# A gated-delta stage: decode moved by a step, start and end reordered, weights requested early

### Which function is being tuned?

```python
def _delta_chunk_step(S, inp):                 # prompt, chunks of 64 tokens
    ...
    T = lax.linalg.triangular_solve(eye + M, eye, left_side=True, lower=True)
    u = jnp.einsum('bhij,bhje->bhie', T, v * beta[..., None])
    w = jnp.einsum('bhij,bhjd->bhid', T, kb * jnp.exp(G)[..., None])
    v_new = u - jnp.einsum('bhcd,bhde->bhce', w, S)
    ...
def step(S, inp):                              # decode, one token per sequence
    S = S * jnp.exp(gt)[..., None, None]
    err = vt - jnp.einsum('bhk,bhkv->bhv', kt, S)
    S = S + jnp.einsum('bhk,bhv->bhkv', kt, err * bt[..., None])
    return S, jnp.einsum('bhk,bhkv->bhv', qt, S)
...
o_a = rmsnorm(o_a, onorm_a) * jax.nn.silu(za)  # 4 heads of 128
```

### What was edited?

- GpSimd forms the first tile's `gtri` ahead of the memsets and the requests. `wfl` is requested behind it; the memsets of the state, the requests of `wlr` and `wv0` and the memset of `lrbT` go into step -1.
- The decode of sequence b is done in step b (0 to 15), no longer in step b+1.
- The decode output is formed inside step 16: its products behind the first chunk's `vn`, its middle part behind the second chunk's `vn`, the norm and the write behind the step's own output norm.
- `wv1`, `wza` and `wrb` are requested in step 15 of the delta stage, once the last reads of the keys and values on TensorE are done; their memory is laid out ahead of that stage.

```diff
         def pool_delta():
-            pool.memset(S[:, :, :].rearrange("p h c -> p (h c)"), 0.0)
-            pool.memset(Sbf[:, :, :].rearrange("p h c -> p (h c)"), 0.0).then_inc(g_zero, 1)
-            pool.dma_start(out=wfl[:, :, :], in_=w_in_blk(QB, 512)).then_inc(ld_fl, 16)
-            pool.dma_start(out=wlr[:, :, :], in_=w_in_blk(LRB, 16)).then_inc(ld_lr, 16)
-            pool.dma_start(out=wv0[:, :, :], in_=w_in_blk(VB, 512)).then_inc(ld_v0, 16)
-            pool.memset(lrbT[:, :], 1.0).then_inc(g_lr, 1)
...
             for step in range(-2, 17):
-                Q, F, b = step + 1, step + 2, step - 1
+                Q, F, b = step + 1, step + 2, step
                 if F < 17:
                     gtri_of(F)
+                if step == -2:
+                    pool.dma_start(out=wfl[:, :, :], in_=w_in_blk(QB, 512)).then_inc(ld_fl, 16)
+                if step == -1:
+                    pool.memset(S[:, :, :].rearrange("p h c -> p (h c)"), 0.0)
+                    pool.memset(Sbf[:, :, :].rearrange("p h c -> p (h c)"), 0.0).then_inc(g_zero, 1)
                 if 0 <= Q < 17:
                     qg_of(Q)
-                if b >= 0:
+                if 0 <= b < 16:
                     dec_state(b)
                 if F < 17:
                     masks(F)
-                if b >= 0:
+                if step == 15:
+                    pool.wait_ge(p_kk, 17)
+                    pool.wait_ge(p_kq, 17)
+                    pool.wait_ge(p_kv, 17)
+                    pool.dma_start(out=wv1[:, :, :], in_=w_in_blk(VB + 512, 512)).then_inc(ld_v1, 16)
+                    pool.dma_start(out=wza[:, :, :], in_=w_in_blk(ZA, 512)).then_inc(ld_za, 16)
+                    pool.dma_start(out=wrb[:, :, :], in_=w_in_blk(RB, 1024)).then_inc(ld_rb, 16)
+                if 0 <= b < 16:
                     dec_diag(b)
                 if F < 17:
                     P0_of(F)
-                if b >= 0:
+                if step == -1:
+                    pool.dma_start(out=wlr[:, :, :], in_=w_in_blk(LRB, 16)).then_inc(ld_lr, 16)
+                    pool.dma_start(out=wv0[:, :, :], in_=w_in_blk(VB, 512)).then_inc(ld_v0, 16)
+                    pool.memset(lrbT[:, :], 1.0).then_inc(g_lr, 1)
+                if 0 <= b < 16:
                     dec_sum(b)
...
         def pe_G(t):
-                pe.wait_ge(d_dt, min(t - 3, 16))
+                pe.wait_ge(d_dt, min(t - 2, 16))
...
         def pe_dec_ks(b):
-            pe.wait_ge(a_eG, min(b + 4, 17))
-            pe.wait_ge(d_tm, min(b + 4, 17))
+            pe.wait_ge(a_eG, min(b + 3, 17))
+            pe.wait_ge(d_tm, min(b + 3, 17))
...
         def pe_delta():
                 if rec:
                     pe_kvo(R, 0)
+                if R == 16:
+                    pe.wait_ge(d_df, 3)
+                    pe.wait_ge(d_dt, 16)
+                    mm(PB[0][:, 0:64], ones_f[:, :], fin[:, 0:64]).then_inc(p_df, 1)
...
-            pe_oT(16)
-            pe.wait_ge(d_df, 3)
-            pe.wait_ge(d_dt, 16)
-            mm(PB[0][:, 0:64], ones_f[:, :], fin[:, 0:64]).then_inc(p_df, 1)
             pe.wait_ge(d_df, 6)
             mm(PB[0][:, 64:128], ones_f[:, :], fin[:, 0:64]).then_inc(p_df, 1)
+            pe_oT(16)
...
         def act_delta():
-            act_oT(16)
             act.wait_ge(p_df, 2)
             af(fin[:, 64:128], PB[0][:, 64:128], AF.Ln, scale=1.0 / 128, bias=eps_col[:, 0:1]).then_inc(a_df, 1)
             act.wait_ge(a_df, 1)
             af(fin[:, 64:128], fin[:, 64:128], AF.Exp, scale=-0.5).then_inc(a_df, 1)
+            act_oT(16)
...
         def dve_delta():
-            dve.wait_ge(g_zero, 1)
             for step in range(-2, 17):
+                if step == -1:
+                    dve.wait_ge(g_zero, 1)
                 if rec:
                     dve_vn(R, 0)
+                if R == 16:
+                    dve_dec_products()
...
                 if two:
                     dve_vn(R, 1)
+                if R == 16:
+                    dve_dec_output()
...
         def pool_gla():
-            pool.dma_start(out=wv[1][:, :, :], in_=w_in_blk(VB + 512, 512)).then_inc(ld_v1, 16)
-            pool.dma_start(out=wza[:, :, :], in_=w_in_blk(ZA, 512)).then_inc(ld_za, 16)
-            pool.dma_start(out=wrb[:, :, :], in_=w_in_blk(RB, 1024)).then_inc(ld_rb, 16)
             pool.memset(Sb[:, :, :].rearrange("p h c -> p (h c)"), 0.0)
```

More of the change, by code:

```diff
@@ L697, in build @@
         ld_lr, ld_v0, g_lr, ld_gk = sem("ld_lr"), sem("ld_v0"), sem("g_lr"), sem("ld_gk")
+        m_steps = sb.top
+        sb.top = m_top
+        wv1, wza = sb("wv1", [128, 8, 512], BF16), sb("wza", [128, 8, 512], BF16)
+        wrb = sb("wrb", [128, 8, 1024], BF16)
+        m_wb = sb.top
+        sb.top = m_steps
+        ld_v1, ld_za, ld_rb = (nc.alloc_semaphore(name=x) for x in "ld_v1 ld_za ld_rb".split())
         def nsq(t):
@@ L1005, in pe_delta @@
             for step in range(-2, 17):
-                R, Q, F, b = step, step + 1, step + 2, step - 1
-                rec, inv, first, dec = R >= 0, 0 <= Q < 17, F < 17, b >= 0
+                R, Q, F, b = step, step + 1, step + 2, step
+                rec, inv, first, dec = R >= 0, 0 <= Q < 17, F < 17, 0 <= b < 16
                 two = rec and len(chunks(R)) == 2
@@ L1285, in dve_dec_dt, with dve_dec_products, dve_dec_output @@
             tt(dtmp[:, :, :], heads(0), bc(decq[:, 4:8, b], 128), ALU.mult).then_inc(d_dt, 1)
+        hb4 = lambda t: t.rearrange("p (h b) -> p h b", h=4)
+        def dve_dec_products():
+            tt(hb4(fin[:, 0:64]), decq[:, 0:4, :], decq[:, 4:8, :], ALU.mult).then_inc(d_df, 1)
+            tt(hb4(odec[:, :]), ksq[:, :, :, 0].rearrange("p b h -> p h b"), hb4(dbc[:, 0:64]), ALU.mult)
+        def dve_dec_output():
+            dve.wait_ge(p_df, 1)
+            tt(hb4(fin[:, 64:128]), derr[:, :, :].rearrange("p b h -> p h b"), hb4(PB[0][:, 0:64]), ALU.mult).then_inc(d_df, 1)
+            dve.wait_ge(d_df, 4)
+            tt(odec[:, :], odec[:, :], fin[:, 64:128], ALU.add).then_inc(d_df, 1)
+            dve.wait_ge(d_df, 5)
+            tt(fin[:, 0:64], odec[:, :], odec[:, :], ALU.mult).then_inc(d_df, 1)
         def dve_delta():
-            dve.wait_ge(g_zero, 1)
             for step in range(-2, 17):
-                R, Q, F, b = step, step + 1, step + 2, step - 1
-                rec, inv, first, dec = R >= 0, 0 <= Q < 17, F < 17, b >= 0
+                R, Q, F, b = step, step + 1, step + 2, step
+                rec, inv, first, dec = R >= 0, 0 <= Q < 17, F < 17, 0 <= b < 16
                 two = rec and len(chunks(R)) == 2
+                if step == -1:
+                    dve.wait_ge(g_zero, 1)
                 if rec:
                     dve_vn(R, 0)
+                if R == 16:
+                    dve_dec_products()
                 if inv:
@@ L1330, in dve_delta @@
                     dve_on(R)
[L1332 to L1340, removed]
             dve.wait_ge(a_df, 2)
@@ L1358, in build @@
         wld, wcount, st_out, n_out = [sem("wld%d" % i) for i in range(3)], [0, 0, 0], sem("st_out"), [0]
[L1364 to L1368, removed]
+        sb.top = m_wb
+        wv = [wv0, wv1]
         ltok = [sb("ltok%d" % i, [128, 512], F32) for i in range(2)]
@@ L1406, in build @@
         b_vb, b_tm, b_Sg, b_Sn, b_qs, b_od, b_gq, b_fi, b_pf = (sem(x) for x in "b_vb b_tm b_Sg b_Sn b_qs b_od b_gq b_fi b_pf".split())
-        ld_v1, ld_za, ld_rb = sem("ld_v1"), sem("ld_za"), sem("ld_rb")
         f_p, f_e, f_w, f_l, f_s, f_o, v_a, v_d = (sem(x) for x in "f_p f_e f_w f_l f_s f_o v_a v_d".split())
```

### Where does the old version spend its time?

The page is one execution under the profiler, slowest core; times in us unless marked ns, Lnnn a source line. Parts: engine busy times, 40 slices in busy tenths (PEclk is TensorE's granted clock), DMA queues, the critical chain, the costliest instruction groups (busy, mean ns, idle before and its releaser), DMA issues.

```text
span 1861.2 us, 29326 instructions; the slowest of 8 cores (1827.1 to 1861.2 us)
## 1 busy us (share of the span) xinstructions
PE 1593.1 (86%) x9360; PEld 897.7 (48%) x9360; DVE 1043.8 (56%) x1705; ACT 818.2 (44%) x1849; POOL 337.5 (18%) x294
## 2 busy tenths in 40 slices
PE   1776747887888868888989899999989999999998
PEld 0433324555555534555555555555555455554553
DVE  1677663666666634555565532333347766565668
ACT  2477643554555525666665442333343131131136
POOL 0010013343344320122112211222110000100000
PEclk9899866886888858888887699999999999999999
DMA  8400012002000024112311681221193431333314
GB/s 182 108 1 1 0 29 34 23 24 47 24 24 24 24 54 77 46 46 66 71 46 46 128 152 38 74 74 56 38 243 109 53 40 18 46 40 40 40 22 182
DMA packets 94547, 111.40 MB, mean 60 GB/s; under 512 B 6386, under 2 KB 77810, under 8 KB 94330
## 3 DMA queue, kind: packets, MB, share of 16 engines
q0 software_dynamic: 44768, 37.28, 14.3%
q1 hardware_dynamic: 47528, 71.27, 12.6%
q10 hardware_dynamic: 2104, 0.98, 0.3%
HBM read 115.75 MB, written 31.04 MB: 79 GB/s over the span
## 4 chain that ended last, share of the span: by engine, by line
PE 51%; DVE 4%; ACT 3%; issue 2%; DMA 2%; DVEq 0%; POOL 0%; ACTq 0%; POOLq 0%; SPq 0%
PE pb L117 50%; DVE onb L134 1%; ACT fE L123 1%; PE pb L120 1%; DMA wsl<-w_ffn_in 1%; DMA wv<-w_in 1%; DVE gtmp L126 1%; ACT L123 1%; DVE gat L126 0%; DVE cvf L134 0%; DVE Sb L134 0%; ACT jk L123 0%; DVE obT L126 0%; ACT eE L123 0%; DVE kt L126 0%
## 5 line engine op out<-in xcount | busy, mean ns | idle before, releaser
L117 PE MATMUL pb<-hT,wsl 128*128 128x416 bf16 x2240 | 410.9, 346 | 20.5 <-ACT pre L123 17.5
L117 PEld LDWEIGHTS pb<-hT,wsl 128*128 128x128 bf16 x2240 | 222.1, 100 | 207.7 <-issue 41.7
L123 ACT ACTIVATE preF<-pb 128x416 f32<-128x416 f32 x110 | 56.4, 522 | 276.8 <-PE pb L117 276.8
L117 PE MATMUL pb<-wsl,aT 128*128 128x512 bf16 (+1 forms) x748 | 163.1, 379 | 0.6 <-DVE aT L126 0.6
L126 DVE TENSOR_TENSOR x<-x,pb 128x512 f32<-128x512 f32 (+1 forms) x136 | 93.3, 686 | 55.5 <-PE pb L117 54.1
L117 PEld LDWEIGHTS pb<-wsl,aT 128*128 128x128 bf16 (+1 forms) x748 | 72.3, 98 | 90.5 <-issue 5.1
L126 DVE TENSOR_TENSOR aT<-gu,pb 128x416 bf16<-128x416 bf16 x110 | 61.9, 585 | 89.4 <-PE pb L117 58.2
L134 DVE SCALAR_TENSOR_TENSOR cvf<-preF,pw,cvf 128x2064 f32<-128x2064 f32 x44 | 104.2, 2368 | 4.6
L1491 POOL TENSOR_TENSOR Sgn<-Sgn,gtmp 128x1024 f32<-128x1024 f32 x16 | 37.9, 2366 | 293.9 <-DVE gtmp L126 293.9
L134 DVE SCALAR_TENSOR_TENSOR cv<-pre,pq,cv 128x2064 f32<-128x2064 f32 x36 | 85.3, 2368 | 3.8
L117 PE MATMUL pb<-wv,hT 128*128 128x512 bf16 (+1 forms) x288 | 80.8, 431 | 7.0 <-DMA wv<-w_in 7.0
(11 more groups left out here) (295 smaller groups left out, 3082.4 us busy)
## 6 DMA issues: line engine op xcount, KB each, us to landing
wsl<-w_ffn_in POOLq DMA_DIRECT2D x22, 512.0 KB, 8.3
x1d<-xr SPq DMA_DIRECT2D x20, 416.0 KB
xst<-xp SPq DMA_DIRECT2D x16, 512.0 KB, 14.6
Sg<-sg SPq DMA_DIRECT2D x16, 512.0 KB, 5.8
ng_s<-Sgn SPq DMA_DIRECT2D x16, 512.0 KB, 3.9
x<-x1d SPq DMA_DIRECT2D x16, 512.0 KB, 14.7
y_p<-preF SPq DMA_DIRECT2D x15, 512.0 KB, 2.6
xr<-xp SPq DMA_DIRECT2D x18, 416.0 KB
```

Source lines behind the costliest of these rows:

```text
L117: return pe.matmul(out, lhsT=lhsT, rhs=rhs, start=first, stop=last)
L123: return act.activation(out=out, in_=in_, func=func, **kw)
```

### How fast was the old version?

| | before |
|---|---|
| time, median of 3 runs | 1851.02 us |
| profiled execution, its time | 1862.76 us |
| its span (core 5, the slowest) | 1861.2 us |
| spans of the 8 cores | 1827.1 to 1861.2 us |
| granted TensorE clock, by core | 0.897 to 0.916 |
| TensorE busy over the span | 1593.1 us (86%) |
| VectorE, ScalarE, GpSimd busy | 1043.8, 818.2, 337.5 us |

### Faster or slower?

New time over old: 0.9885, so faster.

| | after |
|---|---|
| time over the time before | 0.9885, 95% interval 0.9863 to 0.9907 |
| the same in microseconds, on 1850.5 us | 1829 us, 21 us less (interval 17 to 25) |
| profiled execution, its time | 1826.5 us |
| its span (core 7, the slowest) | 1824.9 us |
| spans of the 8 cores | 1806.1 to 1824.9 us |

Two of the four runs after showed one die at a lower clock (1915.62 and 1998.41 us), and such runs are left out of every ratio here and of the medians of the experiments; the other two took 1826.50 and 1827.17 us.

A forecast was written before the change was run, and what follows sets the result against it. Around the change the cores were taken to wait on chains and one transfer, at half clock, not on TensorE throughput. Sum: 8 + 7 + 1.5 - 3 = 13.5 us, from 1851 to about 1837.5 us, range 1827 to 1847.

The forecast's parts named there:

- The end of the delta stage: Last step of the delta stage: decoding sequence 15 a step earlier and folding the output in takes 8 us off the path.
- the stage's barrier follows the last write: End of the delta stage: assumption that the barrier comes after the last write, so the 8 us saved there count.
- The wait for the weights: Start of the GLA stage: weights requested earlier remove TensorE's 6.95 us wait on wv1, all counted, as 7 us.
- The start: Start of the delta stage: wfl requested earlier and mask product moved up take 1.5 us off TensorE's 2.33 us wait.
- The decode added to step 0: Step 0 of the delta stage: an added decode, 1.87 + 2.05 us at half clock, partly in gaps, costs 3 us.
- The way to the other side: Delta stage: GpSimd's requests and memset delay early mask products and step 15's broadcast, clock lower for longer; time 1860 us.

### Why the direction was right and the gain was larger than forecast

The main cause of the measured 21 us: asking for the next stage's weights inside the delta stage took away a wait of TensorE and the half clock that came with it, and moving the decode by a step, with its output formed inside the last step, took the decode off the chain that ended the stage. On the mean of the cores these gave 9.5 and 9.7 us, and 2.7 us were given back at the barrier between them. How the 9.7 us divide between the moved decode and the moved output was not tested. The forecast was 13.5 us, in four terms.

- **The end of the delta stage, 8 us forecast from taking the last decode out of the way of the output norm.** The mechanism held. From the last inverse to the write of the decode output the stage took 14.1 us instead of 23.8 us; to the last write of all it saved 8.8 us on the profiled cores (from the last `wT` at 661.28 us to 685.29 us before, from 648.9 us to 664.10 us after). What failed was "the stage's barrier follows the last write". With the weights under way the barrier followed the store of the final state on five of the 8 cores: 5.3 us on the mean, up to 9.7 us on one core, against 2.6 us. On every core SyncE's wait for that store ended within about 1 us of the landing of `wrb`. With the weights asked for late again the barrier was 2.6 or 2.7 us on all cores, and with the weights early but the old end of the stage it was 2.2 us, so it takes both parts to lose it. The Trainium skill, DMA: Bandwidth & Descriptors, section "Queues, rings and completion order", states that a transfer's completion is written only after every earlier write of the same DMA engine, across its queues; the coinciding ends agree with that, but no run here took `wrb` alone out of the way, so the path inside the DMA engines stays open.
- **The wait for the weights, 7 us forecast.** This term was mis-sized. It was taken from one core as a plain wait. On the mean of the cores the wait was 5.2 us (3.3 to 7.5 us), and the stretch from the GLA stage's first product to its first gate product shrank by 9.5 us: the other 4.3 us were matmuls at 1.2 GHz behind the wait. That the forecast came as near as it did is luck in part, since the core it was read from waited longer than the mean, which hid some of the clock that was left out. Four runs show the cause. Asking late again, with the rest of the change kept, brought the stretch from 13.2 back to 21.9 us. Asking early alone, with the long end of the stage, gave 13.7 us, so it was not the shorter end that brought the clock up. Keeping TensorE busy with products nobody reads during the wait left, where they covered it, a stretch of 16.4 us, longer by the wait alone. An idle wait of 5.8 to 6.2 us put in by hand, with no transfer, cost 10.9 us on six cores and 7.3 to 7.5 us on the other two, and took the time from 0.9885 to 0.9969 of that before. The Trainium skill, TensorE: Matmul & The Clock Gate, section "What's actually happening", has the throttled state as the default, which activity releases; the trace agrees, with 0.50 granted for 20 us around the wait before and 1.00 from the second 10 us on without it. What keeps the clock down so long stays open: on the same core TensorE ran some 12 us almost without a gap behind its wait before it rose.
- **The start, 1.5 us forecast.** It gave 1.3 us, but not as argued. The forecast took 1.5 us off TensorE's wait for the first weights; that wait grew instead, from 2.33 us on the core read to 5.49 us on the slowest core after, because the mask chain ahead of it moved up by some 5 us and the weights by much less. On the mean of the cores the request left 0.5 us earlier after GpSimd's first work in the stage, and its transfer took 10.1 instead of 10.9 us; the other requests no longer follow right behind it, but that this shortened it was not tested. The transfer now sets the first fill on every core.
- **The decode added to step 0, 3 us forecast as a loss.** No loss can be seen, and this is the largest gap between forecast and measurement, 3.8 us: from the first fill to the last mask product, which now holds one more decode, the mean is 337.1 us against 337.9 us. The added 1.87 and 2.05 us were priced at half clock from the last step; in step 0 the matvec took 1.00 us and the broadcast 1.10 us on one core, close to full clock. A microsecond or two could hide in the scatter of this stretch (334 to 342 us over cores).

The way to the other side, GpSimd's longer queue holding up the early steps, shows as a wait of about 1.4 us for a mask product on four cores and not in the stretch. Worked out with the measured rows, the four terms and the barrier are 9.7 - 2.7 + 9.5 + 1.3 + 0.8 = 18.6 us of the 22.2 us by which the mean span fell; the rest lies in stretches that the change does not touch or barely touches, and is not explained beyond their scatter. Part of it may be the same clock: from the first gate product to the last product with `wv` the three kernels in which all cores idled at the start of the GLA stage took 313.3 to 314.3 us, the two without a wait 312.0 and 312.2 us, but single cores scatter from 308 to 322 us.

The two halves alone, late requests with everything else of the change (0.9911) and early requests with nothing else (0.9931), add up to 1.6%, against 1.15% together. The barrier's 2.7 us (0.15%) is one part of that difference; the intervals, 0.3% each, can hold the rest. In the profiled executions, where the mean span fell by 13.5 and 11.6 us with the halves and by 22.2 us with both, the shortfall is 2.9 us, about the barrier alone.

### What carries over to other kernels?

Price a TensorE wait at the start of a stage from the clock of the rows behind it and not from the wait alone: here 3 to 8 us of idle time cost another 1 to 5 us of half clock, so a request made earlier, or work put into the wait, is worth more than the bracket in the row says. When large loads are moved ahead of a barrier, look at which small stores the barrier waits for: they can end with the loads. And before moving work ahead of a transfer, check whether the transfer's own request moves too, since otherwise only its wait grows.

### What did the runs show of the hardware?

- The granted clock stayed at 0.50 through 20 us at the start of the stage with a TensorE wait of 3.35 us in it (core 2 before), though TensorE was busy 9.46 of the second 10 us, and rose only at about 696 us, some 12 us behind the end of the wait; without the wait it was 0.68 over the first 10 us and 1.00 from then on.
- An idle wait of TensorE of 3.3 us or more at the start of the stage cost, over the wait, either about 1 to 2 us or about 5 us of half clock, on different cores of the same run (in the kernel before, with the weights asked for late, and with the idle wait put in).
- Four stores of 64 KB each, which were waited for 1.2 to 3.1 us with the three weight loads not yet asked for or landed, were waited for 3.3 to 9.4 us while 2 MB of weights (`wrb`) were landing, and ended within about 1 us of those.
- A load of 1 MB (`wv1`) made TensorE wait 3.3 us on some cores and 6 to 8 us on others in the same run, in the kernel before and with the late requests.
